# Hybrid attention and mLSTM layer: DRAM scratch of five intermediates laid out by chunk and block

**Profiler page.** The page is one execution under the profiler, slowest core; times in us unless marked ns, Lnnn a source line. Parts: engine busy times, 40 slices in busy tenths (PEclk is TensorE's granted clock), DMA queues, the critical chain, the costliest instruction groups (busy, mean ns, idle before and its releaser), DMA issues. The chain is left out here.

```text
span 2088.2 us, 29248 instructions; the slowest of 8 cores (2038.4 to 2088.2 us)
## 1 busy us (share of the span) xinstructions
PE 1701.6 (81%) x9695; PEld 881.9 (42%) x9695; DVE 1268.9 (61%) x3098; ACT 1016.2 (49%) x2152; POOL 950.0 (45%) x991
## 2 busy tenths in 40 slices
PE   5598599897899999999999746867676768676885
PEld 2243264343455555555555423433343434343432
DVE  2575567674465766766656636564656656565754
ACT  1132123214577877877777644453434444444531
POOL 1365356684111211223313166554656575747544
PEclk9899789899999999999999767988898989898997
DMA  9866541768854565464545443737292938373643
GB/s 242 185 230 204 151 148 52 165 177 174 183 149 129 154 176 151 158 165 137 154 123 160 161 123 96 257 100 234 81 302 82 282 102 274 111 258 126 206 162 126
DMA packets 262310, 347.26 MB, mean 166 GB/s; under 512 B 71568, under 2 KB 225296, under 8 KB 250896
## 3 DMA queue, kind: packets, MB, share of 16 engines
q1 hardware_dynamic: 161888, 244.91, 36.5%
q10 hardware_dynamic: 79984, 80.05, 12.5%
q0 software_dynamic: 20288, 20.45, 6.9%
HBM read 258.43 MB, written 108.40 MB: 176 GB/s over the span
## 5 line engine op out<-in xcount | busy, mean ns | idle before, releaser
L65 PE MATMUL ps<-hB,W 128*128 128x512 bf16 x1536 | 369.0, 384 | 0.0
L83 POOL TENSOR_TENSOR qr<-rt,rt 128x512 bf16<-128x512 f32 x128 | 241.8, 1921 | 176.2 <-DVE rt L83 164.3
L65 PE MATMUL ps<-hT,WA 128*128 128x512 bf16 x1024 | 242.2, 393 | 50.3 <-DVE rt L83 35.8
L71 ACT ACTIVATE Pb<-sm,orow 128x256 bf16<-128x256 f32 (+1 forms) x384 | 182.1, 475 | 97.4 <-DVE orow L92 97.1
L65 PEld LDWEIGHTS ps<-hB,W 128*128 128x128 bf16 x1536 | 144.4, 99 | 146.7 <-issue 11.4
L86 POOL TENSOR_SCALAR ob<-tnh 128x512 bf16<-128x512 f32 x128 | 100.5, 785 | 226.8 <-ACT tnh L71 211.3
L65 PE MATMUL ps<-W,hB 128*128 128x512 bf16 x768 | 183.5, 382 | 5.2 <-DVE rt L83 5.2
L65 PEld LDWEIGHTS ps<-hT,WA 128*128 128x128 bf16 x1024 | 101.3, 101 | 180.9 <-DVE rt L83 42.6
L89 DVE SCALAR_TENSOR_TENSOR cacc<-xm,convw,cacc 128x512 f32<-128x512 bf16 x192 | 159.7, 832 | 6.8
L71 ACT ACTIVATE tnh<-ps 128x512 f32<-128x512 f32 x224 | 131.5, 587 | 54.9 <-PE ps L65 47.8
L92 DVE CUSTOM_DVE_ANT_0 sm<-ps,masks 128x256 f32<-128x256 f32 (+1 forms) x384 | 128.3, 390 | 47.6 <-DMA o_d<-orow 32.6
(11 more groups left out here) (176 smaller groups left out, 3483.4 us busy)
## 6 DMA issues: line engine op xcount, KB each, us to landing
wr<-wbf_d SPq DMA_DIRECT2D x56, 1024.0 KB, 7.7
xt<-x SPq DMA_DIRECT2D x32, 512.0 KB, 10.1
xr<-x ACTq DMA_DIRECT2D x32, 512.0 KB, 9.2
y<-xr SPq DMA_DIRECT2D x32, 512.0 KB, 8.3
o_d<-orow SPq DMA_DIRECT2D x96, 132.0 KB, 3.3
q_d<-qr SPq DMA_DIRECT2D x96, 128.0 KB, 1.9
orr<-o_d ACTq DMA_DIRECT2D x21, 528.0 KB, 10.1
W<-w_in POOLq DMA_DIRECT2D x9, 1024.0 KB, 25.6
```

The source lines that it names most:

```text
L65: return self.real.matmul(*a, **k) if self.real is not None else Nothing()
L71: return self.real.activation(*a, **k) if self.real is not None else Nothing()
L83: return self.real.tensor_tensor(*a) if self.real is not None else Nothing()
```

**Timings so far.**

- median of 3 runs: 2099.98 us (2090.81 to 2106.85)
- the profiled execution: 2090.01 us, its span 2088.2 us
- spans of the eight cores: 2038.4 to 2088.2 us
- TensorE (PE) busy: 1701.6 us, 81%
- VectorE (DVE) busy: 1268.9 us, 61%
- ScalarE (ACT) busy: 1016.2 us, 49%
- GpSimd (POOL) busy: 950.0 us, 45%
- DMA packets: 262310, of them 71568 under 512 B and 225296 under 2 KB
- moved: 347.26 MB, mean 166 GB/s
- chain that ended last: PE 10%, POOL 9%, DVE 8%, issue 5%, ACT 3%, ACTq 3%, DMA 3%

**Task.**

```python
h = (_layer_norm(x) * (1.0 + scale[:, None]) + shift[:, None]).astype(dt)
proj = h @ w_in          # 1024 -> 8192
q_a, k_a, v_a, z_a, x_m, z_m, o_m, g_a, g_m = jnp.split(proj, offs, axis=-1)
...                      # rotary q, k; three groups of windowed attention
wgt = jax.nn.softmax(jnp.stack(lses, axis=0), axis=0)
o_att = jnp.sum(wgt[..., None] * jnp.stack(outs, axis=0), axis=0).reshape(B, S, ATT_KV_WIDTH)
y_att = (o_att * jax.nn.silu(z_a.astype(f32))).astype(dt) @ w_pa
xc = jax.nn.silu(_causal_conv(x_m, conv_w, conv_b))
...                      # qm, km from xc, vm from x_m, gates from all three
hm = _mlstm_chunkwise(qm, km, vm, log_i, log_f)
...                      # times sigmoid(o_m), layer norm per head
hm = hm.reshape(B, S, M_WIDTH) + skip_m.astype(f32) * xc
y_m = (hm * jax.nn.silu(z_m.astype(f32))).astype(dt) @ w_pm
merged = jax.nn.sigmoid(g_a) * y_att + jax.nn.sigmoid(g_m) * y_m
out = (merged @ w_out).astype(f32)
res = alpha * x.astype(f32) + gate[:, None] * out
return (_layer_norm(res) * ln_g.astype(f32) + ln_b.astype(f32)).astype(dt)
```

**Change tried.** Five scratch tensors in DRAM get another layout, and their stores and loads follow. xm_d is held by chunk (32 chunks, partition, 8 x 128), xc_d, ga_d and zm_d by block (8 blocks, partition, 8 x 512), and o_d by row with the three groups side by side. What a partition loads for a chunk or a block stands in one run. A store of xm is cut in four runs of 256 bytes per partition; the stores of the others keep runs of 1 KB (o_d: 1056 bytes, now 3168 apart). The three loads of orr become one. Nothing in the computation or in the order of the work changes.

```diff
-    xm_d = scratch("xm_d", [8, P, S_LEN])
-    xc_d = scratch("xc_d", [8, P, S_LEN])
+    xm_d = scratch("xm_d", [NBLK * 4, P, D])
+    xc_d = scratch("xc_d", [NBLK, P, 8 * BLK])
...
-    ga_d = scratch("ga_d", [8, P, S_LEN])
-    zm_d = scratch("zm_d", [8, P, S_LEN])
-    o_d = scratch("o_d", [3, S_LEN, 264], F32)
+    ga_d = scratch("ga_d", [NBLK, P, 8 * BLK])
+    zm_d = scratch("zm_d", [NBLK, P, 8 * BLK])
+    o_d = scratch("o_d", [S_LEN, 3, 264], F32)
...
-            return o_d[0][p0 * BLK + m * P:p0 * BLK + (m + 1) * P, :]
+            return o_d[p0 * BLK + m * P:p0 * BLK + (m + 1) * P, 0, :]
...
-                sp.dma_start(out=xm_d[n][:, cols_], in_=xm[jj % 3][:, 3:515]).then_inc(*d_xm[jj % 3].inc(b, n))
+                sp.dma_start(out=xm_d[4 * b:4 * b + 4, :, n * P:(n + 1) * P].rearrange("c p n -> p c n"), in_=xm[jj % 3][:, 3:515].rearrange("p (c n) -> p c n", c=4)).then_inc(*d_xm[jj % 3].inc(b, n))
...
-                dst = (ga_d if kind == "ga" else zm_d)[n][:, cols_]
+                dst = (ga_d if kind == "ga" else zm_d)[b][:, n * BLK:(n + 1) * BLK]
...
-                sp.dma_start(out=xc_d[s - 1][:, b * BLK:(b + 1) * BLK], in_=xc[jj % 3][:]).then_inc(*d_xc[jj % 3].inc(jj))
+                sp.dma_start(out=xc_d[b][:, (s - 1) * BLK:s * BLK], in_=xc[jj % 3][:]).then_inc(*d_xc[jj % 3].inc(jj))
...
-            ac.dma_start(out=xmc[c % 2][:], in_=xm_d[:, :, c * P:(c + 1) * P].rearrange("j p n -> p j n")).then_inc(*d_cxm[c % 2].inc(c))
+            ac.dma_start(out=xmc[c % 2][:].rearrange("p j n -> p (j n)"), in_=xm_d[c]).then_inc(*d_cxm[c % 2].inc(c))
...
-            ac.dma_start(out=xcc[a % 2][:], in_=xc_d[:, :, a * BLK:(a + 1) * BLK].rearrange("j p n -> p j n")).then_inc(*d_cxc[a % 2].inc(a))
+            ac.dma_start(out=xcc[a % 2][:].rearrange("p j n -> p (j n)"), in_=xc_d[a]).then_inc(*d_cxc[a % 2].inc(a))
...
-            for g in range(3):
-                ac.dma_start(out=orr[:, :, g, :], in_=o_d[g][a * BLK:(a + 1) * BLK, :].rearrange("(t p) c -> p t c", p=P)).then_inc(*d_cor.inc(a))
+            ac.dma_start(out=orr[:].rearrange("p t g c -> p t (g c)"), in_=o_d[a * BLK:(a + 1) * BLK].rearrange("(t p) g c -> p t (g c)", p=P)).then_inc(*d_cor.inc(a))
...
-            ac.dma_start(out=dst[:], in_=src[:, :, a * BLK:(a + 1) * BLK].rearrange("j p n -> p j n")).then_inc(*s.inc(a))
+            ac.dma_start(out=dst[:].rearrange("p j n -> p (j n)"), in_=src[a]).then_inc(*s.inc(a))
```

More of the change, by code:

```diff
@@ L454, in o_rows @@
         if g == 0:
-            return o_d[0][p0 * BLK + m * P:p0 * BLK + (m + 1) * P, :]
+            return o_d[p0 * BLK + m * P:p0 * BLK + (m + 1) * P, 0, :]
         if g == 1:
-            return o_d[1][p0 * BLK:(p0 + 1) * BLK, :].rearrange("(i r) c -> r i c", r=4)[m]
-        return o_d[2][p1 * 2048:(p1 + 1) * 2048, :].rearrange("(i r) c -> r i c", r=16)[4 * p0 + m]
+            return o_d[p0 * BLK:(p0 + 1) * BLK, 1, :].rearrange("(i r) c -> r i c", r=4)[m]
+        return o_d[p1 * 2048:(p1 + 1) * 2048, 2, :].rearrange("(i r) c -> r i c", r=16)[4 * p0 + m]
     def GM_PM(b):
@@ L707, in store_tile @@
             kind, n = STEPS[s][i]
-            cols_ = slice(b * BLK, (b + 1) * BLK)
             if kind == "xm":
@@ L751, in sync_prog @@
                     sp.wait_ge(*d_ob[at % 4].of(at))
-                sp.dma_start(out=xcc[0][:], in_=xc_d[:, :, 0:BLK].rearrange("j p n -> p j n")).then_inc(*d_cxc[0].inc(0))
+                sp.dma_start(out=xcc[0][:].rearrange("p j n -> p (j n)"), in_=xc_d[0]).then_inc(*d_cxc[0].inc(0))
                 for c in range(2):
-                    sp.dma_start(out=xmc[c][:], in_=xm_d[:, :, c * P:(c + 1) * P].rearrange("j p n -> p j n")).then_inc(*d_cxm[c].inc(c))
+                    sp.dma_start(out=xmc[c][:].rearrange("p j n -> p (j n)"), in_=xm_d[c]).then_inc(*d_cxm[c].inc(c))
                     sp.dma_start(out=omc[c][:], in_=om_d[c * P:(c + 1) * P, :]).then_inc(*d_com[c].inc(c))
@@ L761, in sync_prog @@
         phase2_done(sp)
-        for g in range(3):
-            sp.dma_start(out=orr[:, :, g, :], in_=o_d[g][0:BLK, :].rearrange("(t p) c -> p t c", p=P)).then_inc(*d_cor.inc(0))
+        sp.dma_start(out=orr[:].rearrange("p t g c -> p t (g c)"), in_=o_d[0:BLK].rearrange("(t p) g c -> p t (g c)", p=P)).then_inc(*d_cor.inc(0))
         sp.dma_start(out=zac[:], in_=za_d[0:BLK, :].rearrange("(t p) c -> p t c", p=P)).then_inc(*d_cza.inc(0))
```

**Effect.** Run time went down by 1.1%.

The kernel after takes 2083.07 us (median of 4 runs), the kernel before 2103.41 us in the same session. The ratio is 0.9893, 95% interval 0.9852 to 0.9934: about 22 us, or 1.1%, faster. One of the four runs (2197.8 us), in which one die ran at a lower clock, is not in the ratio. The forecast was 2052 us, more than twice the gain.

The account below looks back on a forecast made before the run. It took the last stage to be limited by TensorE (busy 577.2 of 788 us) stopping for ScalarE, held by its DMA issues: 2100 - 45 (stop) - 7 (wr) + 4 (xm stores) = 2052 us, range 2018 to 2090.

Parts of the forecast that it names:

- The stop at orr: Last stage: orr and zac issues fall from 9.14 to about 2 us, nearly ending TensorE's 6.90 us stop; 45 us gained.
- What fills the queue: ScalarE's queue, last stage: long orr issues read as a queue still full of zmc's pieces, issued at 1520.12; no separate size.
- That the time of this stop would be kept: Last stage: the 7 x 6.5 = 45 us from TensorE's stop were subtracted in full from the kernel's time.
- xm as a pure cost: Stage from 500 to 1160 us: xm stores in 256-byte rather than 1 KB pieces cost 4 us; no gain entered for xm.
- The price in stage two: Middle stage: small xm stores cost 4 us; strongest opposing case, 0.9 us lost in each of 96 steps, 86 us, giving 2134.
- The wait for the weights (wr): Last stage, before 1524.54: the 2.92 us wait for wr may shrink, put at 7 x 1 = 7 us.
- the 6.8 of hTc: Last stage: zmc and gac get hTc's shape; one-run loads land faster, hTc in 6.9 us against 14.3 and 12.6.

**Why the prediction was right in direction and wrong in size.**

The main cause of the measured outcome: in the last stage, stage three, the load of xm for a chunk used to be 1024 pieces of 256 bytes on ScalarE's queue, and where the attention rows (orr) and za (zac) had been issued just ahead of it, the load of om (omc) right behind it was held, 2.35 to 10.16 us each time, with ScalarE standing still in the middle of the state update. With nothing but the xm load ahead, omc took 0.59 us in the median: it is the pieces together that hold it. In one run of 2 KB per partition the xm load is 128 pieces and hardly anything is held there: omc issues took 48.4 us of stage three before and 16.6 after. Changing xm's layout alone gave a ratio of 0.9906, the whole change 0.9893, all of the change except xm 1.006. Putting the pieces back into the xm load of the finished kernel, with stores and place in DRAM as they were, made it 1.012. With all layouts as before and only the omc load issued later, away from the state update, the ratio was 0.9953 (0.9907 to 1.0), about half of xm's gain, as part of the hold moved to orr and zac; how much of xm's gain goes through the issue of omc alone is not settled.

- The stop at orr. The prediction said that long orr and zac issues hold ScalarE and with it TensorE, that they would fall from 9.14 to about 2 us, and that this is worth 7 x 6.5 = 45 us. The issues did fall, to 2.66 us in the block compared, and TensorE's idle time there fell from 17.8 to 1.8 us on the mean core, from 25.6 to 1.5 between the slowest cores of the two profiles. The term was mis-sized: it took one block's stop of 6.90 us for all seven, where the stops of over 2 us on that core were 2.59, 6.90, 6.32, 5.50 and 2.86 us, 24 in all.
- What fills the queue. The prediction read the long orr issues as a queue still full of the pieces of zmc. That was a part of it: with xc, ga and zm changed alone, zmc being a load of zm, orr and zac issues fell from 40.3 to 26.3 us, with the attention rows' layout changed alone to 12.3, so orr's own pieces weigh more.
- That the time of this stop would be kept. It was not looked at which issue comes next. With the attention rows' layout changed alone, the stop went to 0.3 us and the kernel became 1.1% slower: omc issues grew from 48.4 to 85.8 us, and TensorE's idle time behind the state update from 23.8 to 63.1. What shortened one held issue let ScalarE run into the next. In the full change xm's fewer pieces keep part of the time: against the kernel with xm changed alone, the idle time at the stop fell by 13.1 us, and that behind the state update rose by 7.9, from 14.6 to 22.5, though omc issues grew by only 1.7. Why it rose stays open.
- xm as a pure cost. The prediction gave xm only a price, 4 us for its small stores, and no gain. Its load was the gain.
- The price in stage two. 690.6 us against 682.0 is 8.6 us, twice the 4 forecast; 690.4 in the kernel after with its xm load put back into pieces, which has the same stores. By these traces it is not a price of the xm stores by themselves: with xm changed alone stage two took 682.1 us, with xc, ga and zm alone 686.4, with o_d alone 682.1, with all but xm 684.5. It is largest where all are together. But each of these is one execution, and on single cores stage two varies by up to 14 us within one; that the parts together cost more is not shown beyond that, and why was not tried.
- The wait for the weights (wr), put at 7 us, fell from 13.3 to 10.6 us on the mean core. The loads of zmc and gac came to 10.4 and 11.1 us, not to the 6.8 of hTc.
- The clock, which the sum left out. In the kernel before, after TensorE had been busy for 2.09 of the 7 us up to 1537.0, its granted clock stood at 0.50, the lower of its two levels (1.2 and 2.4 GHz), from 1537.0 to 1543.8. Over stage three the mean granted clock of the cores rose from 0.867 before to 0.884 after, and TensorE's busy time there fell from 643.8 to 637.1 us, so some 7 of the 24.2 us of the mean core may be the clock's (an estimate from these two; a few of the matmuls are missing from the traces). No run held the clock apart from the stops.

The sum on the cores that set the end: stage three 31 us shorter where 52 was forecast, stage two 8.6 longer where 4 was. That the forecast lay on the right side was in part luck: what the prediction counted on, without xm, measured 1.006, and the gain came from a load that it had given no worth. Beyond xm, the other layouts took 7.7 us more off stage three (869.3 to 861.6) and put 8.5 onto stage two (682.1 to 690.6), which comes to nothing.

That the loads share one queue is what the Trainium skill says too, in "DMA: Bandwidth & Descriptors", section "Queues, rings and completion order": ScalarE's DMAs all go through one row of rings, one on each DMA engine, and the pieces of a ring are consumed in order. The traces are in line with it: a load of 128 runs took 11.15 us to issue behind loads of 512, 512 and 1024 pieces, and 0.66 us in the median behind the 1024 alone. The same page of the Trainium skill, section "Why small descriptors are slow (HBM only)", puts a fixed overhead on each packet, and reckons it for pieces of 256 bytes. The direction agrees here: the xm load of one chunk landed in 5.5 us in pieces and in 4.1 in runs, and where ScalarE had issued nothing in the 12 us before, in 3.7 and in 2.8.

**What to carry to other kernels.**

When an engine that computes also issues loads, look at each issue's duration, min, median and max. Here one at several microseconds among many at half of one was paying for pieces issued ahead of it, so count the pieces of all the loads ahead and try to cut those. Before adding up a hold's worth, add it over all the blocks, and ask which issue comes next on that queue and what waits behind it; a hold that only moves may land in a worse place. A layout that trades small loads for small stores is a trade between stages: for xm it paid, where ScalarE issued the loads between its activations and SyncE, which computes nothing, the stores.

**What the runs showed of the hardware that was not expected.**

- The duration of an issue does not follow its own pieces. The xm load of 1024 pieces was issued in 0.38 us in the median (2.7 at most, behind another load of 1024), omc with 128 runs behind it in up to 13.9 us on the slowest core with o_d changed alone. Not its pieces alone did it: with nothing else issued in the 12 us before, omc took 0.59 us in the median.
- Making one load quicker to issue made the kernel 1.1% slower, with the same bytes and 8448 packets fewer.
- 64 stores of 128 KB in 256-byte pieces, where 1 KB runs had been, cost stage two nothing that shows when they were the only change: 682.1 us against 682.0, one execution each, at 4.6 us to landing against 4.5.
